# A router's product and its exponential moved ahead of the shared expert's first product

### What is the reference?

```python
x = ln_affine(DN_ALPHA * x + gate1 * mixer(u, p), p['ln1_g'], p['ln1_b'])
u = ln_plain(x) * (1.0 + scale2) + shift2
...
scores = jax.nn.sigmoid((xt @ p['w_router']).astype(jnp.float32))   # 1024 -> 64
choice = scores + p['router_bias'].astype(jnp.float32)
...
shared = swiglu(xt, p['w_sh_in'], p['w_sh_out'])                   # 1024 -> 2*256, 256 -> 1024
```

### Which lines change?

In TensorE's stream the router's product goes from behind the transposes of the gated tile to ahead of the shared expert's first product. In ScalarE's stream the exponential and the table load behind it go from behind the copy of `hT` to ahead of SiLU. The waits move along with them.

```diff
             for i in range(1, NT + 1):
                 act.wait_ge(ut_mm, i)
                 if i > 1:
-                    act.wait_ge(log_mm, i - 1)
+                    act.wait_ge(h_mm, i - 1)
                 nc.scalar.activation(uT[:], pU[:].rearrange("p a (k t) -> p (a k) t", t=P), ACT.Copy).then_inc(ut_copied, 1)
+                act.wait_ge(log_mm, i)
+                if i > 1:
+                    act.wait_ge(m_ready, i - 1)
+                nc.scalar.activation(ez[:], pB[:, LOG:LOG + N_EXP], ACT.Exp, scale=-1.0).then_inc(ez_ready, 1)
+                silu_table()
                 act.wait_ge(h_mm, i)
...
                 nc.scalar.activation(hT[:], pH[:, 0:FC * P].rearrange("p (c t) -> p c t", t=P), ACT.Copy).then_inc(ht_copied, 1)
-                act.wait_ge(log_mm, i)
-                if i > 1:
-                    act.wait_ge(m_ready, i - 1)
-                nc.scalar.activation(ez[:], pB[:, LOG:LOG + N_EXP], ACT.Exp, scale=-1.0).then_inc(ez_ready, 1)
-                silu_table()
...
                 if 1 <= i <= NT:
                     pe.wait_ge(ut_copied, i)
+                    if i == 1:
+                        pe.wait_ge(r_in, 48)
+                    if i > 1:
+                        pe.wait_ge(ez_ready, i - 1)
+                    if i > 2:
+                        pe.wait_ge(slots_ready, i - 2)
+                    for k in range(KD):
+                        m = nc.tensor.matmul(pB[:, LOG:LOG + N_EXP], uT[:, k, :], wr[:, k, :], start=(k == 0), stop=(k == KD - 1))
+                    m.then_inc(log_mm, 1)
                     if i > 1:
                         pe.wait_ge(ht_copied, i - 1)
                     else:
                         pe.wait_ge(w_in, 48)
-                        pe.wait_ge(r_in, 48)
                     for k in range(KD):
                         m = nc.tensor.matmul(pH[:], uT[:, k, :], wsi[:, k, :], start=(k == 0), stop=(k == KD - 1))
...
                     m.then_inc(ht_mm, 1)
-                    if i > 1:
-                        pe.wait_ge(ez_ready, i - 1)
-                    if i > 2:
-                        pe.wait_ge(slots_ready, i - 2)
-                    for k in range(KD):
-                        m = nc.tensor.matmul(pB[:, LOG:LOG + N_EXP], uT[:, k, :], wr[:, k, :], start=(k == 0), stop=(k == KD - 1))
-                    m.then_inc(log_mm, 1)
                     pe.wait_ge(ht_copied, i)
```

### What did one profiled run look like?

How to read it: one execution, slowest core, us unless ns; L and a number is a source line. 1 busy time by engine, 2 the same in 40 slices (tenths; PEclk the granted TensorE clock), 3 DMA queues, 4 the chain that set the end, 5 groups by cost and what they waited for, 6 DMA issues and landing times. The chain is left out here.

```text
span 3327.0 us, 35313 instructions
## 1 busy us (share of the span) xinstructions
PE 2927.0 (88%) x10040; PEld 1449.5 (44%) x10040; DVE 1510.9 (45%) x2437; ACT 724.4 (22%) x1327; POOL 651.6 (20%) x698
## 2 busy tenths in 40 slices
PE   8599998442999989989938999999999999999990
PEld 1254444111555544545524444444444444444440
DVE  0233323797777746777752333333333333333335
ACT  0111111464655631111110111111111111111114
POOL 0000000000000001323322332323233333332333
PEclk9799999776999999999978999999999999999995
DMA  8401101102000012121117779797777777798746
GB/s 324 184 23 45 44 19 35 57 28 107 11 10 10 14 74 89 58 95 58 51 49 246 205 212 311 188 299 203 207 240 202 209 207 227 215 293 274 203 93 240
DMA packets 166356, 470.67 MB, mean 141 GB/s; under 512 B 15046, under 2 KB 23622, under 8 KB 163334
## 3 DMA queue, kind: packets, MB, share of 16 engines
q1 hardware_dynamic: 120922, 312.04, 26.1%
q0 software_dynamic: 44784, 155.59, 19.6%
q10 hardware_dynamic: 576, 2.10, 0.2%
HBM read 362.06 MB, written 103.43 MB: 140 GB/s over the span
## 5 line engine op out<-in xcount | busy, mean ns | idle before, releaser
L1593 PE MATMUL ex_pH<-ex_wi,ex_xT 128*128 x2080 | 916.9, 594 | 2.2 <-DVE ex_xT L1517 2.2
L1593 PEld LDWEIGHTS ex_pH<-ex_wi,ex_xT 128*128 128x128 f32 x2080 | 396.1, 191 | 501.2 <-issue 501.2
L1617 PE MATMUL ex_pY<-ex_wo,ex_hT 128*128 x1032 | 472.0, 600 | 0.0
L1521 DVE TENSOR_TENSOR ex_h<-ex_silu,ex_pH 128x256 f32<-128x256 f32 x130 | 54.7, 421 | 714.8 <-ACT ex_silu L1495 714.8
L1495 ACT ACTIVATE ex_silu<-ex_pH 128x256 f32<-128x256 f32 x130 | 50.0, 384 | 1268.1 <-PE ex_pH L1593 1268.1
L1547 DVE SCALAR_TENSOR_TENSOR ex_y<-ex_pY,ex_wgt,ex_G 128x1024 f32<-128x1024 f32 x129 | 165.6, 1284 | 268.5 <-POOLq L1478 152.2
L1617 PEld LDWEIGHTS ex_pY<-ex_wo,ex_hT 128*128 128x128 f32 x1032 | 185.4, 189 | 189.4 <-issue 185.1
L1473 POOL DMA_INDIRECT s_acc<-ex_y,ex_sidx x129 | 205.9, 1596 | 283.2 <-DVE ex_y L1547 277.0
L1464 POOL DMA_INDIRECT ex_xg<-s_u,ex_gidx x133 | 206.3, 1551 | 108.3 <-POOL ex_gidx L1461 86.5
L421 PE MATMUL ip_pF<-ip_uT,ip_w 128*128 128x512 f32 x512 | 222.3, 592 | 0.0
L887 PE MATMUL at_pS<-kT,qT 64*128 64x512 f32 x256 | 145.1, 648 | 69.0 <-DMA at_qx<-qT 69.0
(11 more groups left out here) (245 smaller groups left out, 3475.7 us busy)
## 6 DMA issues: line engine op xcount, KB each, us to landing
ex_wi<-in_w_exp_in SPq DMA_DIRECT2D x64, 2048.0 KB, 13.3
ex_wo<-in_w_exp_out SPq DMA_DIRECT2D x64, 1024.0 KB, 16.6
ada_w<-in_w_ada SPq DMA_DIRECT2D x16, 1536.0 KB, 8.1
ip_x<-in_x POOLq DMA_DIRECT2D x5, 2048.0 KB, 9.7
mx_x<-in_x SPq DMA_DIRECT2D x16, 512.0 KB, 3.6
s_u<-v SPq DMA_DIRECT2D x16, 512.0 KB, 2.8
s_acc<-mx_x SPq DMA_DIRECT2D x16, 512.0 KB, 2.6
out_z<-s_acc SPq DMA_DIRECT2D x16, 512.0 KB, 11.7
```

The lines of the kernel that those rows point to most:

```text
L1593: m = nc.tensor.matmul(pH[:], xT[:, k, :], wi[:, bass.ds(slot, 1), k, :].rearrange("p a f -> p (a f)"), start=(k == 0), stop=(k == KD - 1))
L1617: m = nc.tensor.matmul(pY[:, h, :], hT[:, c, :], wo[:, bass.ds(slot, 1), c, h * 512:(h + 1) * 512].rearrange("p a d -> p (a d)"), start=(c ...
```

### How long did it take before?

| what | value |
|---|---|
| time, median of 3 runs | 3332.02 us (3325.95 to 3335.07) |
| profiled execution | 3328.7 us, its span 3327.0 us |
| TensorE (PE) busy | 2927.0 us, 88% of the span |
| VectorE (DVE) busy | 1510.9 us, 45% |
| ScalarE (ACT) busy | 724.4 us, 22% |
| mixing stage | about 1262 to 1720 us of the span |
| weight load of TensorE in this stage, median | 190 ns |

### Did it help?

New time over old: 1.0056, so slower.

The changed kernel takes 3347.88 us (median; 3346.56 to 3353.41), the kernel before 3330.11 us beside it: a ratio of 1.0056 with a 95% interval of 1.0037 to 1.0075. The profiled execution has a span of 3344.9 us, 17.9 us more than before.

A forecast was written before the change was run, and what follows sets the result against it. The prediction took TensorE to bound the mixing stage; a 0.8 us gap plus 0.3 us of waiting, 1.1 us for each of 15 to 16 tiles, added about 17 us, giving 3348 us, range 3339 to 3356.

The forecast's parts named there:

- TensorE bounds the stage, so moving a product can gain nothing: Mixing stage: TensorE is busy 60 of 60 us, so moving a product within its stream gains nothing by itself.
- The copy of the hidden tile is uncovered and costs 0.8 us a tile: Shared expert's second product: without the router's product before it, it waits for ScalarE's hidden-tile copy, about 0.8 us per tile.
- VectorE's reserve is used up and adds 0.3 us: Normalised tile's transposes: TensorE arrives after 11.6 us, VectorE's tile is ready at 11.9, another 0.3 us of waiting.
- The earlier exponential wins nothing: ScalarE's exponential comes earlier, but VectorE's routing did not wait for it, so nothing is won.
- 1.1 us for 15 to 16 tiles makes 17 us: Mixing stage total: 1.1 us lost in each of 15 to 16 tiles, about 17 us slower.

### Why the time was forecast rightly, and the cause only in part

**The main cause.** The change made the kernel 0.56% slower (3330.11 to 3347.88 us) because it put the router's product, 1.73 us of TensorE's time, into a closed loop of the mixing stage. A step of this stage runs from one addition of the attention projection on VectorE to the next. After the change the loop in it runs: VectorE adds the finished attention projection and normalises the tile (11.74 us from the start of the addition until TensorE's transposes of the normalised tile start), transposes 0.93, first half of the next attention projection 3.44, router's product 1.73, shared expert's first product 6.92, second half of the projection 3.63 until VectorE adds it. These stretches follow one another, so their sum is the measured step, 28.39 us; that they form a loop is seen from the waits, of TensorE at the transposes for VectorE's tile and of VectorE's addition for the projection. Before, the router's product stood behind the projection, while VectorE was normalising; the same loop would have needed only 11.74 us and the 14.81 us from the transposes to the next addition, 26.55 us, and TensorE's own work of 27.36 us was the limit. The 1.73 us, and 0.11 us by which mainly the transposes and the shared product took longer, lengthen the 26.55 us to 28.39.

The runs show it. In the changed kernel TensorE also stands idle behind the transposes of the hidden tile (the shared expert's gated result), until ScalarE has copied them. With half of the next recurrent projection put into that gap the step stayed at 28.39 us. With the same edit, and a quarter of the attention projection (1.72 us) moved out of the loop, from behind the normalised tile's transposes to ahead of them, the step was back at 27.36 us, although the router's product and the exponential stayed ahead of the shared product.

**TensorE bounds the stage, so moving a product can gain nothing: held.** Ten of the fifteen steps were 27.36 or 27.37 us before, and 28.39 or 28.40 us after. Before, TensorE was busy for all 60 us of a stretch of them; after, for 58.91 of 60, as the loop is the limit and no longer TensorE's own work.

**The copy of the hidden tile is uncovered and costs 0.8 us a tile: this step failed.** The wait appeared where it was said to, but smaller, 0.64 us by starts (0.86 between the hidden tile's transposes and the second product, where 0.22 lay between the transposes and the router's product): the product started 0.06 us behind the end of the copy, where 0.2 us had been reckoned. And it was not a cost in the changed kernel. With half of the next tile's recurrent projection put into that gap, the step stayed at 28.39 us and the kernel at 3346.95 us; TensorE waited 0.81 us for the normalised tile in its place. The gap does cost where TensorE is the limit: in the kernel before, with the router's product moved only from behind the hidden tile's transposes to ahead of them, the step grew by 0.69 us and the kernel to 3338.04 us. But two waits on one engine may be added, each at its price, only if the second doesn't shrink when the first grows.

**VectorE's reserve is used up and adds 0.3 us: the right place, the wrong share.** The round through VectorE was the cause of the whole 1.03 us and not of a rest. The forecast had reckoned when TensorE would arrive at the normalised tile with the gap in its stream, and so called a part of the loop's excess by the name of the gap. The total per step, 1.1 us forecast and 1.03 measured, was right because a wait in one place took from the wait in the other; it could not have told which edit helps.

**The earlier exponential wins nothing: held.** It also cost nothing in an ordinary step: ScalarE reloads its tables twice in each tile, 1.28 us each, and with both waits of TensorE taken away (for the copy and for the normalised tile) these loads left the step at 27.36 us. "ScalarE: Activation LUTs" of the Trainium skill, section "What ACT_TABLE_LOAD costs", gives about 1283 ns for the load, and the trace agrees with its 1.28 us.

**1.1 us for 15 to 16 tiles makes 17 us: the sum came out, its parts did not, and that is partly luck.** The ten ordinary steps make 10.3 us. The first three intervals grew by 1.79, 1.43 and 1.26 us, the two in which VectorE folds the second batch's weights by -0.06 and 3.03, and the end of the stage, from the last addition to the storing of the count table, by 2.04. That is 19.8 us from the first addition on; in the two profiled executions that addition also came 2.45 us earlier and what followed the stage took 0.6 us longer, which leaves the 17.9 us between the spans. The edges, 9.5 us in sum, were not in the forecast; that they make up for the ordinary steps that it counted too many is luck.

Of the edges the trace explains these. In the third interval 1.03 us are those of every step; for the other 0.23 us the router's product starts 0.18 us late, 0.32 us behind the start of VectorE's copy of an earlier tile's slot numbers, which a folding of the shared expert's second weights (2.35 us) delays here, and runs 0.08 us longer. With both waits of the ordinary step taken away this step was still 28.63 us, and there the trace shows 1.03 us of idle time of TensorE ahead of the product, again ended 0.32 us behind the start of that copy: the change moved this wait ahead together with the product. In the longer of the two folding intervals the product's 1.73 us stand behind the wait for the folded weights, and 1.49 us come from a lower clock, as told below. At the end the router's product, now first in line, took 3.46 us, while the stretch from the hidden tile's transposes to the second product, where it stood before, became 1.10 us shorter and the shared product behind it ended 0.38 us sooner after its start. The excess of the first two intervals was not traced.

With both waits taken away the kernel still took 3335.24 us against 3327.6 us. In its trace the folding interval is 2.90 us longer than before; 1.73 us of that are the router's product, but 1.03 us are the normalised tile's transposes, which that edit itself had put behind the wait. Its end is 2.94 us longer. That trace is of the fastest of ten executions and has only 2.0 us more than before, so the rest of the 7.6 us between the medians stays open.

### What carries over to other kernels?

When an instruction moves in the stream of the limiting engine, draw the loop that goes through the other engines and back, and ask whether the instruction goes into it or out of it: behind the point where another engine's long work starts it adds nothing to the loop, and ahead of it it is paid in full once the loop's reserve (here 0.8 us) is gone. A gap that repeats on an engine that seems to be the limit is not yet a cost. The Trainium skill, "Perfetto Trace Analysis", section "Optimization Strategy", tells to look for the gaps on the limiting engine and for what blocks it there; here the gap with the clearest releaser, 0.47 us in every step, gave back nothing when it was filled, so a gap has to be filled alone, in one run, before its length is put into a sum.

### What did the runs show of the hardware?

A slightly longer idle time of TensorE cost more than its length. Behind the wait for the second batch's folded weights the first half of the attention projection runs at a lower granted clock. The timeline of before, and behind it the busy time of that stretch by engine (columns: stretch, its length, busy time and instructions of PE, PEld, DVE, ACT and POOL; the granted clock stands before the last two):

```profile
1463.83 5.17 PE L1300 MATMUL mx_pA<-mx_wo,qT 128*128 128x512 f32 x8 [3.94 <-DVE mx_wo L1162]
```

```profile
1463.83:1468.84 5.01, 5.01 (x8) 2.24 (x9) 4.20 (x24) 0.00 (x0) 1.86 (x2) 0.70 0.01 0
```

The same two views of the changed kernel:

```profile
1468.65 6.66 PE L1300 MATMUL mx_pA<-mx_wo,qT 128*128 128x512 f32 x8 [5.24 <-DVE mx_wo L1162]
```

```profile
1468.65:1475.15 6.50, 6.50 (x9) 2.69 (x10) 5.39 (x28) 0.00 (x0) 2.97 (x3) 0.54 0.01 0
```

After 3.94 us of idle time the mean granted clock was 0.70 of full speed and the half took 5.01 us; after 5.24 us it was 0.54, near the lower level of 1.2 GHz, and the half took 6.50 us, where it takes 3.44 us in an ordinary step at 2.4 GHz. These 1.49 us and the router's 1.73 us behind the wait, less 0.23 us by which VectorE's folding ended sooner after the addition, make 2.99 of the interval's 3.03 us. The longer idle time doesn't need the product's new place: in the kernel before, with the router's product moved only from behind the hidden tile's transposes to ahead of them, TensorE stood 5.26 us there, and the half took 6.57 us at a granted clock of 0.53:

```profile
1466.29:1472.86 6.57, 6.57 (x8) 2.72 (x9) 5.36 (x30) 0.00 (x0) 2.97 (x3) 0.53 0.01 0
```

At the end of the stage the changed kernel shows the same. TensorE stands 7.00 us ahead of the last tile's transposes (5.95 before) and 1.11 us behind them (1.11 before); then the router's product, now first in line, takes 3.46 us from its start at 1701.01 to the next at 1704.47, at a granted clock of 0.50, where it takes 1.73 us in an ordinary step:

```profile
1701.01:1704.47 3.46, 3.46 (x16) 3.46 (x17) 2.67 (x19) 0.00 (x0) 2.75 (x3) 0.50 0.04 5
```
